# The filter network's three products at u tiles 0, 3 and 5 instead of 0, 2 and 4

## What was changed

The network's three products move to just before u tiles 0, 3 and 5 on TensorE (from 0, 2 and 4), and so do the second and third argument on VectorE and the second and third sine on ScalarE. ScalarE's first sine, which stood ahead of the middle tap of u tile 0, now stands behind that of u tile 1. The plan of the banks follows. Nothing is computed otherwise.

```diff
+NETWORK_AT = (0, 3, 5)
 FILTERS_AFTER = {5: (0, (0, 1)), 6: (0, (2, 3)), 9: (1, (0, 1)), 10: (1, (2, 3))}
...
-            jobs += [("mlp", l, j // 2)] if j in (0, 2, 4) else []
+            jobs += [("mlp", l, NETWORK_AT.index(j))] if j in NETWORK_AT else []
...
                 network(0)
                 for j in range(12):
-                    if j in (2, 4):
-                        network(j // 2)
+                    if j in NETWORK_AT[1:]:
+                        network(NETWORK_AT.index(j))
...
-                act.wait_ge(*after("mlp_arg", l, 0))
-                a(aT[0:FW, :], aT[0:FW, :], ACT.Sin).then_inc(up("mlp_sb", l, 0), 1)
                 def decays(turn, tbs):
...
                 for j in range(12):
-                    if j in (2, 4):
-                        act.wait_ge(*after("mlp_arg", l, j // 2))
-                        span_ = FW * (DIRS if j == 4 else 1)
-                        a(aT[0:span_, :], aT[0:span_, :], ACT.Sin).then_inc(up("mlp_sb", l, j // 2), 1)
+                    if j in (2,) + NETWORK_AT[1:]:
+                        n = NETWORK_AT.index(j) if j != 2 else 0
+                        act.wait_ge(*after("mlp_arg", l, n))
+                        span_ = FW * (DIRS if n == 2 else 1)
+                        a(aT[0:span_, :], aT[0:span_, :], ACT.Sin).then_inc(up("mlp_sb", l, n), 1)
                     if j == 5:
                         decays(0, (0, 1))
                     conv_mid(j)
...
                 for j in range(12):
-                    if j in (2, 4):
-                        mlp_arg(j // 2)
+                    if j in NETWORK_AT[1:]:
+                        mlp_arg(NETWORK_AT.index(j))
                     conv(j)
```

## What the kernel has to compute

```python
h = rms_norm(x, pre_norm[l], NORM_EPS)
proj = h @ w_in[l]
q, k, v, z_a, u_h, z_h, g_a, g_h = jnp.split(proj, splits, axis=-1)
...
up = short_conv3(u_h, conv_w[l], conv_b[l])      # three taps along the sequence, 12 tiles of 128 channels
...
a = jnp.sin(freq * (z @ w1 + b1))                # the filter network: three products, each with a sine,
a = jnp.sin(freq * (a @ w2 + b2))                # 64 wide, from a table of positions alone
a = jnp.sin(freq * (a @ w3 + b3))
decay = jnp.exp(-t * jnp.abs(deltas)[None, :])
h = ((a @ w_out) * decay)                        # filters, then their spectrum
```

## Baseline

| What | Value |
|---|---|
| Time, median of 3 runs | 2119.2 us (2115.18 to 2119.32) |
| Time of the profiled execution | 2117.37 us |
| Its span in the profile | 2115.4 us |
| TensorE busy (matmul) | 2017.3 us, 95% |
| VectorE busy | 1255.8 us, 59% |
| ScalarE busy | 917.8 us, 43% |
| GpSimd busy | 648.8 us, 31% |
| Granted TensorE clock, mean | 0.972 of full |
| Chain that ended last | PE 73%, DVE 21%, ACT 3%, issue 2%, DMA 1% |

### Its profile

One profiled execution on the slowest core, in us unless ns is written; L12 is line 12 of the kernel. 1 busy time (PEld: TensorE's weight loads), 2 busy tenths in 40 slices (PEclk: granted clock), 3 DMA queues, 4 the chain that ended last, 5 costly groups with the idle time before them and its releaser, 6 DMA issues.

```text
span 2115.4 us, 28250 instructions
## 1 busy us (share of the span) xinstructions
PE 2017.3 (95%) x10992; PEld 1523.0 (72%) x10992; DVE 1255.8 (59%) x1986; ACT 917.8 (43%) x1482; POOL 648.8 (31%) x308
## 2 busy tenths in 40 slices
PE   8999999999999999999899999899999999989997
PEld 6667874657667786467777787677777868867776
DVE  4688945456679874555648765545234777464432
ACT  4432245333442235343347437445234753554531
POOL 2323431223323332033334312223533432222252
PEclk9999999998999999999899999899999999989998
DMA  6223221142231232131322101112232210111232
GB/s 228 85 91 119 84 101 50 60 139 80 101 122 61 103 112 70 42 128 60 111 84 90 39 15 46 60 50 95 96 114 89 90 58 15 37 59 51 72 106 81
DMA packets 47858, 174.26 MB, mean 82 GB/s; under 512 B 5646, under 2 KB 6286, under 8 KB 46320
## 3 DMA queue, kind: packets, MB, share of 16 engines
q1 hardware_dynamic: 47600, 172.34, 24.0%
q10 hardware_dynamic: 128, 0.13, 0.0%
HBM read 157.77 MB, written 14.68 MB: 82 GB/s over the span
## 4 chain that ended last, share of the span: by engine, by line
PE 73%; DVE 21%; ACT 3%; issue 2%; DMA 1%; DVEq 0%; ACTq 0%
PE bank L628 14%; PE bank L637 13%; PE bank L642 12%; PE bank L745 4%; PE bank L757 2%; PE bank L1171 2%; PE bank L1151 2%; PE bank L828 1%; PE bank L673 1%; PE bank L842 1%; PE bank L905 1%; DVE arena L1968 1%; DVE arena L1972 1%; PE bank L765 1%; DVE arena L1970 1%
## 5 line engine op out<-in xcount | busy, mean ns | idle before, releaser
L2531 POOL TENSOR_TENSOR w_lo<-wraw,w_hi 128x1024 fp32r<-128x1024 f32 (+2 forms) x248 | 590.4, 2382 | 1325.3 <-ACT w_hi L1241 1325.3
L1241 ACT ACTIVATE w_hi<-wraw 128x1024 fp32r<-128x1024 f32 (+2 forms) x248 | 253.0, 1020 | 688.1 <-PE bank L642 429.8
L628 PE MATMUL bank<-h_hi,w_hi 128*128 128x512 f32 x1568 | 410.9, 404 | 6.8 <-DVE arena L2258 5.6
L637 PE MATMUL bank<-h_lo,w_hi 128*128 128x512 f32 x1568 | 389.4, 390 | 0.2
L642 PE MATMUL bank<-h_hi,w_lo 128*128 128x512 f32 x1536 | 379.5, 389 | 0.0
L628 PEld LDWEIGHTS bank<-h_hi,w_hi 128*128 128x128 f32 x1568 | 294.7, 191 | 98.6 <-issue 31.8
L637 PEld LDWEIGHTS bank<-h_lo,w_hi 128*128 128x128 f32 x1568 | 295.1, 188 | 64.3 <-DVE h_lo L1807 1.6
L642 PEld LDWEIGHTS bank<-h_hi,w_lo 128*128 128x128 f32 x1536 | 288.3, 188 | 59.8
L745 PE MATMUL bank<-arena,wdir 128*128 128x512 f32 x256 | 114.7, 599 | 1.2 <-DMA wdir<-in_w_direct 1.2
L2004 DVE CUSTOM_DVE_ANT_0 arena<-bank,arena 128x512 f32<-128x512 f32 x64 | 44.2, 691 | 89.7 <-PE bank L828 88.4
L2437 DVE TENSOR_TENSOR bank<-bank,con 128x128 f32<-128x128 f32 x64 | 19.2, 299 | 129.1 <-PE bank L1157 128.1
(11 more groups left out here) (403 smaller groups left out, 3192.7 us busy)
## 6 DMA issues: line engine op xcount, KB each, us to landing
wraw<-in_w_split SPq DMA_DIRECT2D x220, 512.0 KB, 3.2
wdir<-in_w_direct SPq DMA_DIRECT2D x16, 512.0 KB, 3.9
x_park<-arena SPq DMA_DIRECT2D x3, 2048.0 KB, 6.2
arena<-x_park SPq DMA_DIRECT2D x3, 2048.0 KB, 7.8
wraw<-in_w_split SPq DMA_DIRECT2D x12, 384.0 KB, 3.1
hg_park<-arena SPq DMA_DIRECT2D x2, 2048.0 KB, 8.7
arena<-hg_park SPq DMA_DIRECT2D x2, 2048.0 KB, 8.1
wraw<-in_w_split SPq DMA_DIRECT2D x16, 256.0 KB, 2.6
```

What stands on the lines that cost most here:

```text
L628: mm(ps[0:wd, 0:S], hi[:, k, :].bitcast(F32R), h_hi[:, k, :].bitcast(F32R), start=k == 0 and not begun, stop=False)
L637: ins = mm(ps[0:wd, 0:S], hi[:, k, :].bitcast(F32R), h_lo[:, k, :].bitcast(F32R), start=False, stop=bool(parts) and k == KT - 1)
L1241: a(w_hi[:, n % 2, 0:f].bitcast(F32R), wraw[:, n % 2, 0:f], ACT.Copy).then_inc(hi_done, 1)
L2531: nc.gpsimd.tensor_tensor(w_lo[:, n % 2, 0:f].bitcast(F32R), wraw[:, n % 2, 0:f], w_hi[:, n % 2, 0:f], ALU.subtract).then_inc(lo_done, 1)
```

## On the chip

The kernel now needs 0.76% more time.

With the change the kernel takes 2133.91 us (median of 4 runs, 2131.73 to 2135.93) against 2118.3 us before (median of 4 runs, 2115.18 to 2119.32): ratio 1.0076, 95% interval 1.0064 to 1.0088, so 15.6 us slower by the medians. The profiled execution took 2131.73 us, its span is 2129.7 us, 14.3 us more than before.

The account below looks back on a forecast made before the run. TensorE was taken to bound the u tiles. Delay of 8 us in both layers, plus 3 for clock and split meetings, minus 4 won in layer 1: +7 us, 2126 us, 8 times in 10 between 2120 and 2133.

Parts of the forecast that it names:

- The direction and the path: Slower, chance 0.75: filters wait about 1 us for the third sine, decays begin 5.0 us later, spectrum has no slack.
- the length of the chain behind the tap: VectorE, tile 5's taps to last filter sum: no gap up to that sum, so the spectrum begins 5.0 us later against tile 4.
- 1 to 4 us in all: Added loss for a lower clock behind the new gaps and for VectorE meeting GpSimd's weight splits elsewhere; counted as 3.
- the delay itself: Spectrum 5.0 us later against tile 4, tile 4 itself 1.05 us earlier: 4 us lost per layer, 8 in both.
- The gain: Layer 1 alone, second product: the 2.45 us wait for the first sine and most of the slow start go, about 4 us.
- The way to the other side: VectorE makes up its delay before the spectrum; only the 1 us sine waits stay against 4 us won: 2117 us.

## Afterwards

### Why the prediction was wrong, and where it was right

**Main cause.** The change made the kernel 15.6 us slower because of the network's third product, moved from two tiles ahead of the filters to one. ScalarE does the third sine and the filters' first decays ahead of the middle tap of u tile 5; with the sine 5 us later the tap comes late, VectorE's filter sums end late, and TensorE stood 4.9 and 4.8 us ahead of the first spectrum of the two layers, where it had stood not at all. With the third product moved alone, nothing else, the kernel took 2132 to 2135 us; with it alone put back 2118.7; with the decays done ahead of the sine, the product still at its new place, 2119.2; and with GpSimd kept from VectorE's sums, product and tap as late as ever, 2119.2. So the late tap and the stretched sums behind it make the loss together.

**The direction and the path: right.** The prediction said that the third sine would cost a wait of about 1 us ahead of the filters (measured 0.87), that the decays and tile 5's tap would come 5.0 us later against tile 4, 4 us after the product's own move is taken off (measured: taps from 69.15 to 73.47, 4.3 us, 0.3 of which the whole execution was late), and that the spectrum had no slack for it. All of that is in the trace.

**The step that failed: the length of the chain behind the tap.** The prediction moved VectorE's chain from the taps of tile 5 to the last filter sum as a block, 17.4 us long, and put what GpSimd's splits and a lower clock would add at "1 to 4 us in all". The chain became 19.62 us, in both layers: the sum of two SBUF tiles met a weight split of GpSimd three times instead of twice and took 2.1 to 2.2 us each time instead of 0.69; before, the two meetings took 2.3 and 1.3 us. That is 2.25 us in each layer, 4.5 in both. The longer wait let TensorE's granted clock fall to 0.50, and the spectrum took 12.3 and 11.7 us instead of 9.9, 4.2 us in both. Together 8.7 us where the prediction's middle was 3 and its upper end 4: 5.7 us of the 7.9 by which it fell short (2126 forecast, 2120 to 2133 as range, 2133.9 measured). The rest is small: a new wait of 1.2 us in layer 1, told below, 1.5 us between the two layers, where nothing was changed and which stays unexplained, and about 1 us less than forecast for the delay itself. With GpSimd held until the sums were done, and the tap as late as ever, the chain was 15.1 us, the wait ahead of the spectrum 0.4 us and the kernel took 2119.2: without any meeting the same late tap costs nearly nothing. At the old length of 17.4 us it would have left about 2.6 us of wait (an estimate, 4.89 less 2.25), and with the sine's 0.87 that is 3.5 us per layer, so the 4 us that the prediction put on the delay itself were about right.

The Trainium skill states the rule, on its page "SBUF — State Buffer", section "Who interferes with whom": a VectorE instruction with two inputs in SBUF contends with a GpSimd instruction that reads SBUF, their shared port pair is an exclusive lock, and the order of issue decides which of the two is blocked. The traces agree: after the change the sum that started at 77.01 under GpSimd's split of 76.29 to 78.67 ended at 79.22, 0.55 us behind it, and the product with the decay, whose other input lies in a bank, stays at 0.68 to 0.69 us all 32 times, also at 74.92 under a split that ran until 75.18.

**Why the meetings multiplied.** GpSimd's split of the weights follows ScalarE's, which follows a full u tile. Before, VectorE's third sum was over (82.25) when the split that tile 7 releases began (82.72), the fourth met only that split's end, and all sums were done (86.52) before the split that tile 8 releases (88.16). With the chain 4 us late against TensorE the splits behind tiles 6, 7 and 8 began at 76.29, 85.06 and 89.48, each 0.7 us ahead of one of the sums. That with tile 7 was itself late: ScalarE's part of it stood behind a decay that had waited for VectorE. So the delay brought on more delay; a chain moved as a block against two other engines does not keep its length.

**The gain: right in kind, smaller in the end.** The prediction put 4 us on the wait of 2.45 us for the first sine in layer 1 and the slow matmuls behind it. Both are gone in the trace, some 4.0 us (2.45 and 1.6). But the weight splits that were held behind that sine now run during the six VectorE operations of its argument (two of them took 2.8 us instead of 0.68), and a new wait of 1.16 us came with it, which the prediction did not have. In the timed runs nothing of the gain is to be seen: the third product alone took 2133.5, the full change 2133.9 us. Whether that is spread between runs or something else that the rest of the change costs stays open.

**The way to the other side** (VectorE makes up its delay, 2117 us) did not come by itself. It came nearly so once the meetings were taken away, with 2119.2 us.

### What to carry to other kernels

When work is moved a tile later on one engine, follow it through the program order of every engine that shares its wait: here the wait for the sine itself cost 0.87 us in each layer, and what stood behind it on ScalarE, the tap of the next tile, cost most of the rest. Work that needs nothing of the awaited result belongs ahead of the wait: doing the decays before the sine's wait took back all of the loss. And before a chain of VectorE is moved in time, look at what GpSimd does at its new place: operations on two SBUF inputs may be three times as long there.

### What the runs showed of the hardware

- VectorE's sum of two SBUF tiles of 128x512 in f32 took 0.69 us alone and 1.3 to 2.9 us where it began under one of GpSimd's weight splits (2.4 us). It ended about 0.55 us after the split, however early or late it had begun: the sums at 75.59 and 84.47 before, 2.32 and 1.32 us long, ended 0.55 us after splits that ended at 77.36 and 85.24. The same kind of operation with one input in a bank took 0.69 us always. In layer 1 the meeting took operations on 64 partitions from 0.68 to 2.8 us as well.
- The granted clock fell to its lower level (0.50) in 4.89 us without matmuls, and the spectrum went from 9.90 to 12.34 us; the 0.87 us ahead of the filters left no mark on it (the filter matmuls behind it took 2.11 us, as before).
- With the third product put back, the eight matmuls behind a wait of 1.21 us in layer 1 took 3.33 us instead of 2.11, with the granted clock at 0.50 from 560 to 562 us; a wait of 1.36 us stood 8 us ahead of it. In layer 0 a single wait of 0.97 us at the same place left them at 2.11.
